# A transformer layer on one core: two of four token tiles normalised and transposed alone ahead of the first projections, the other two behind the context

**Profiler page.** How to read it: one execution, slowest core, us unless ns; L and a number is a source line. 1 busy time by engine, 2 the same in 40 slices (tenths; PEclk the granted TensorE clock), 3 DMA queues, 4 the chain that set the end, 5 groups by cost and what they waited for, 6 DMA issues and landing times.

```text
span 925.7 us, 11604 instructions
## 1 busy us (share of the span) xinstructions
PE 868.7 (94%) x4131; PEld 441.6 (48%) x4131; DVE 413.0 (45%) x758; ACT 257.0 (28%) x536; POOL 41.6 (4%) x70
## 2 busy tenths in 40 slices
PE   3999999799999999959999999999999999999996
PEld 2445645555666545544445444444444445434532
DVE  2117443767777713353434343433343334333435
ACT  3034222576566523211210121012111111111102
POOL 2101011000000001030000000000000000000002
PEclk9999999999999999959999999999999999999998
DMA  9985413400000170077999999999999999999993
GB/s 326 384 324 193 172 41 142 181 2 1 1 1 1 69 296 1 2 270 261 381 394 389 397 397 391 393 397 397 388 396 397 394 390 397 397 390 394 397 395 120
DMA packets 104584, 246.67 MB, mean 266 GB/s; under 512 B 5844, under 2 KB 6044, under 8 KB 104552
## 3 DMA queue, kind: packets, MB, share of 16 engines
q1 hardware_dynamic: 103712, 244.36, 70.3%
q0 software_dynamic: 528, 1.28, 0.5%
q10 hardware_dynamic: 312, 0.60, 0.2%
HBM read 244.13 MB, written 2.10 MB: 266 GB/s over the span
## 4 chain that ended last, share of the span: by engine, by line
PE 90%; DVE 4%; ACT 3%; issue 2%; DMA 1%; SPq 0%; POOL 0%; DVEq 0%; ACTq 0%
PE PS L847 24%; PE PS L905 12%; PE PS L598 6%; PE PS L739 6%; PE PS L513 5%; PE PS L691 4%; PE PS L835 4%; PE PS L816 3%; PE PS L817 3%; PE PS L836 3%; PE PS L675 3%; PE PS L463 2%; PE PS L826 2%; PE PS L656 2%; ACT Pb L1089 2%
## 5 line engine op out<-in xcount | busy, mean ns | idle before, releaser
L847 PE MATMUL PS<-slot,xT 128*64 128x512 f32 x1024 | 226.2, 594 | 1.1 <-DVE xT L1537 1.1
L847 PEld LDWEIGHTS PS<-slot,xT 128*64 128x64 f32 x1024 | 71.8, 137 | 143.5 <-issue 143.5
L1553 DVE TENSOR_TENSOR acc<-PS,acc 128x512 f32<-128x512 f32 x128 | 80.5, 680 | 99.7 <-PE PS L836 99.7
L905 PE MATMUL PS<-slot,hidT 128*64 128x512 f32 x512 | 116.7, 598 | 0.8 <-DVE hidT L1576 0.8
L905 PEld LDWEIGHTS PS<-slot,hidT 128*64 128x64 f32 x512 | 34.1, 136 | 64.3 <-issue 63.3
L1150 ACT ACTIVATE xg<-PS 128x512 f32<-128x512 f32 x16 | 9.6, 600 | 197.0 <-PE PS L817 197.0
L598 PE MATMUL PS<-win,hT 128*128 128x512 f32 (+1 forms) x160 | 57.7, 511 | 0.0
L1089 ACT ACTIVATE Pb<-PS,nm 128x768 f32<-128x768 f32 (+2 forms) x64 | 52.4, 819 | 19.2 <-DVE nm L1389 18.6
L835 PE MATMUL PS<-yH,MT 128*128 128x512 f32 x136 | 57.5, 423 | 0.0
L739 PE MATMUL PS<-wout,oT 128*128 128x512 f32 x128 | 56.5, 594 | 0.8 <-ACT oT L1067 0.8
L1359 DVE COPY PT<-PS 128x512 f32<-128x512 f32 (+2 forms) x64 | 37.8, 591 | 39.3 <-PE PS L677 38.8
(11 more groups left out here) (222 smaller groups left out, 1028.9 us busy)
## 6 DMA issues: line engine op xcount, KB each, us to landing
slot<-in_w_gate SPq DMA_DIRECT2D x128, 512.0 KB, 11.3
slot<-in_w_up SPq DMA_DIRECT2D x128, 512.0 KB, 11.4
slot<-in_w_down SPq DMA_DIRECT2D x64, 1024.0 KB, 13.3
mslot<-in_w_mod SPq DMA_DIRECT2D x12, 2048.0 KB, 10.3
win<-in_w_in SPq DMA_DIRECT2D x8, 768.0 KB, 15.6
wout<-in_w_out SPq DMA_DIRECT2D x1, 4096.0 KB, 12.9
xin<-in_x SPq DMA_DIRECT2D x2, 1024.0 KB, 6.7
x<-in_x SPq DMA_DIRECT2D x1, 2048.0 KB, 7.7
```

What stands on the lines that cost most here:

```text
L847: last = mm(PS[CAP * e:CAP * (e + 1), 3 + m, :], xT[:, k, CAP * e:CAP * (e + 1)], slot[j][:, e, k % 4, :], start=(k == 0), stop=(k == KD - 1))
L905: last = mm(PS[CAP * e:CAP * (e + 1), 6 + n, :], hidT[:, f, CAP * e:CAP * (e + 1)], down_slot(4 + f // 2)[:, e, f % 2, n * 512:(n + 1) * 512],
L1553: tt(a, PS[:, (5, 6, 7, 0, 1, 5, 6, 7)[s], :], a, ALU.add).then_inc(acc_added, 1)
```

**Timings so far.**

| what | value |
|---|---|
| time, median of 3 runs (range) | 926.53 us (925.37 to 926.88) |
| profiled execution, its own time | 927.49 us |
| span of that execution | 925.7 us |
| TensorE (PE) busy | 868.7 us, 94% |
| VectorE (DVE) busy | 413.0 us, 45% |
| ScalarE (ACT) busy | 257.0 us, 28% |
| mean DMA rate | 266 GB/s |
| chain that ended last, by engine | PE 90%, DVE 4%, ACT 3%, issue 2%, DMA 1% |

**Reference program.**

```python
mod_x = (silu(c) @ w_mod + b_mod)          # 6 parts of 1024: sh1, sc1, g1, sh2, sc2, g2
mod_c = (silu(c_ctx) @ w_mod + b_mod)
hx = rms_norm(x, attn_pre_norm) * (1 + sc1) + sh1        # 512 tokens
hc = rms_norm(ctx, attn_pre_norm) * (1 + csc1) + csh1    # 256 tokens
p  = h @ w_in                              # 1024 -> 1536: q, k, v of two groups of heads
# RoPE and norms of heads, windowed and global attention, w_out, residual
# then a mixture of 32 experts over the 512 tokens, residual
```

**Change tried.** Only tiles 0 and 1 of x are squared, scaled and transposed before the half sums, two k to a bank, and modulated by VectorE in `hT` as before. The first modulation chunk is computed ahead of these transposes. Tiles 2 and 3 are loaded behind the context; ScalarE squares them, VectorE scales them, TensorE transposes them inside the projection of tile 1, and ScalarE modulates them as it takes them out of PSUM. The constants come in two loads: identity, selectors and exponents first, on ScalarE's queue; tables and masks on SyncE's queue behind `win` 3. GpSimd's small loads wait for chunk 2 and for the second half of x.

```diff
-for _name, _width in (("ident", P), ("cos", NT * HD), ("sin", NT * HD), ("sel", 2 * 12),
-                      ("iota", CAP), ("rev", EPG), ("half", 8), ("prev", P), ("next", P), ("before", P)):
+for _name, _width in (("ident", P), ("sel", 2 * 12), ("half", 8), ("cos", NT * HD), ("sin", NT * HD),
+                      ("iota", CAP), ("rev", EPG), ("prev", P), ("next", P), ("before", P)):
...
-            load_x(1)
             load_mod(0)
             load_mod(2)
             load_w_in(range(0, KD // 2))
+            sp.dma_start(cst[:, CST_FIRST:], cst_dram[:, CST_FIRST:CST_KEPT]).then_inc(cst_rest_in, 16)
+            sp.dma_start(cst_raw[:, :], cst_dram[:, CST_KEPT:]).then_inc(cst_rest_in, 16)
             load_mod(1)
             load_mod(3)
             load_w_in(range(KD // 2, KD))
             sp.dma_start(xin[:, NT:, :], ctx_tok[0].rearrange("(t p) d -> p t d", p=P)).then_inc(ctx_in, 16)
+            load_x(1)
...
-            def x_transposes(ks):
-
-                pe.wait_ge(xn_ready, NT)
-                for k in ks:
-                    if k >= 6:
-                        pe.wait_ge(xta_out if k % 2 else xtx_out, 1)
-                    for ti in range(NT):
-                        last = tr(PS[:, k % 6, ti * P:(ti + 1) * P], xin[:, ti, k * P:(k + 1) * P], ident)
-                    last.then_inc(xt_done, 1)
+            def x_transposes(first, j, bank):
+
+                for k in (2 * j, 2 * j + 1):
+                    for n in range(2):
+                        a = k % 2 * 2 * P + n * P
+                        last = tr(PS[:, bank, a:a + P], xin[:, first + n, k * P:(k + 1) * P], ident)
+                last.then_inc(xt_done, 1)
...
-            x_transposes(range(0, KD // 2))
             pe.wait_ge(spad_ready, 2)
             pe.wait_ge(bmod_in, 16)
             mod_chunk(0)
-            x_transposes(range(KD // 2, KD))
+            pe.wait_ge(xn_ready, 2)
+            for j in (0, 1):
+                x_transposes(0, j, j)
             mod_spread(0)
+            for j in (2, 3):
+                x_transposes(0, j, j)
             mod_chunk(2)
             mod_spread(2)
...
                             if n == 2:
-                                if k == KD // 2:
-                                    pe.wait_ge(hTc_ready, KD)
+                                if k < KD // 2 + 3:
+                                    pe.wait_ge(xta_out, 2 + (6, 8, 4)[k - KD // 2])
                                 head_transposes(0, [k - KD // 2])
...
                         if n == 1:
                             ctx_transposes((3,))
+                            pe.wait_ge(xn_ready, 4)
+                            for j in (0, 1):
+                                pe.wait_ge(hTc_ready, 4 + 2 * j)
+                                x_transposes(2, j, 1 + j)
                             mod_spread(4)
                             mod_chunk(5)
+                            pe.wait_ge(hTc_ready, KD)
+                            x_transposes(2, 2, 0)
+                            pe.wait_ge(xta_out, 2 + 2)
+                            x_transposes(2, 3, 1)
...
+            act.wait_ge(x_in[1], 16)
+            for n in range(2):
+                in_squares(4 + n, 2 + n, xin[:, 0, :])
+
+            def x_out(j, bank):
+
+                act.wait_ge(xt_done, KD // 2 + j + 1)
+                for k in (2 * j, 2 * j + 1):
+                    fn(hT[:, k, 2 * P:SEQ], PS[:, bank, k % 2 * 2 * P:(k % 2 + 1) * 2 * P], ACT.Identity,
+                       bias=modcol[:, 0, 0, k:k + 1], scale=modcol[:, 1, 0, k:k + 1]).then_inc(xta_out, 1)
...
                 if t == 0:
                     ctx_out((3,))
+                    for j, bank in enumerate((1, 2, 0, 1)):
+                        x_out(j, bank)
...
-                    ts(hT[:, k, 0:SEQ], hT[:, k, 0:SEQ], modcol[:, 1, 0, k:k + 1], modcol[:, 0, 0, k:k + 1],
+                    ts(hT[:, k, 0:2 * P], hT[:, k, 0:2 * P], modcol[:, 1, 0, k:k + 1], modcol[:, 0, 0, k:k + 1],
...
+            dve.wait_ge(in_rstd, 3)
+            for ti in (2, 3):
+                ts(xin[:, ti, :], xin[:, ti, :], rstd[:, S_IN + ti:S_IN + ti + 1], None, ALU.mult).then_inc(xn_ready, 1)
```

More of the change, by code:

```diff
@@ L64 @@
 CST_KEPT = CST["prev"][0]
+CST_FIRST = CST["cos"][0]
 def shape_constants():
@@ L202, in backbone_layer @@
     cst = keep("cst", [P, CST_KEPT], F32)
-    cst_raw = at("cst_raw", [P, CST_WIDTH - CST_KEPT], F32, 148 * KB)
+    cst_raw = at("cst_raw", [P, CST_WIDTH - CST_KEPT], F32, 76 * KB)
     identb = keep("identb", [P, P], BF16)
@@ L252, in backbone_layer @@
         slot_used = [sem(f"slot_used{j}_{h}") for j in range(6) for h in range(2)]
-        (act_own, dve_own, pool_own, bf_ready, spad_zero, cols_done, spad_ready, ncol_ready, in_sq, in_rstd, xn_ready,
+        (cst_rest_in, dve_own, pool_own, bf_ready, spad_zero, cols_done, spad_ready, ncol_ready, in_sq, in_rstd, xn_ready,
          mod_done, modrow_ready, modx_done, modx_taken, xt_done, hTx_ready, hTc_ready, qkv_done,
          pn_ready, bsq_ready, brstd_ready, roped, high_ready, heads_ready, stk_t) = map(sem, (
-            "act_own", "dve_own", "pool_own", "bf_ready", "spad_zero", "cols_done", "spad_ready", "ncol_ready",
+            "cst_rest_in", "dve_own", "pool_own", "bf_ready", "spad_zero", "cols_done", "spad_ready", "ncol_ready",
             "in_sq", "in_rstd", "xn_ready", "mod_done", "modrow_ready", "modx_done", "modx_taken",
@@ L452, in _ @@
             pe.wait_ge(stage_in, 96)
-            pe.wait_ge(cst_in, 32)
+            pe.wait_ge(cst_in, 16)
             tr(PS[:, 7, 0:40], stage[:, :], ident[0:40, 0:40]).then_inc(cols_done, 1)
@@ L519, in _ @@
             mod_chunk(0)
-            x_transposes(range(KD // 2, KD))
+            pe.wait_ge(xn_ready, 2)
+            for j in (0, 1):
+                x_transposes(0, j, j)
             mod_spread(0)
+            for j in (2, 3):
+                x_transposes(0, j, j)
             mod_chunk(2)
             mod_spread(2)
-            pe.wait_ge(xtx_out, KD // 2)
-            pe.wait_ge(xta_out, KD // 2)
+            pe.wait_ge(xtx_out, 2)
+            pe.wait_ge(xta_out, 2)
             for k in range(KD // 2):
@@ L952, in _ @@
             fn = nc.scalar.activation
-            act.dma_start(cst[:, :], cst_dram[:, 0:CST_KEPT]).then_inc(cst_in, 16)
-            act.dma_start(cst_raw[:, :], cst_dram[:, CST_KEPT:]).then_inc(cst_in, 16)
+            act.dma_start(cst[:, 0:CST_FIRST], cst_dram[:, 0:CST_FIRST]).then_inc(cst_in, 16)
             act.wait_ge(row_zero, 1)
@@ L966, in mod_row, with in_squares @@
                 fn(modrow[0:98, :], PS[0:98, 6, :], ACT.Copy).then_inc(modrow_ready, 1)
[L968 to L979, removed]
+            def in_squares(done, ti, junk_row):
+                if done:
+                    act.wait_ge(in_sq, done)
+                fn(junk_row, xin[:, ti, :], ACT.Square, accum_out=ss[:, S_IN + ti:S_IN + ti + 1]).then_inc(in_sq, 1)
+            act.wait_ge(x_in[0], 16)
+            for ti in range(2):
+                in_squares(ti, ti, junk_in[:, :])
+            act.wait_ge(in_rstd, 1)
+            fn(xin[:, 1, :], xin[:, 1, :], ACT.Copy, scale=rstd[:, S_IN + 1:S_IN + 2]).then_inc(xn_ready, 1)
+            mod_row(0)
+            for j in (1, 3):
+                act.wait_ge(xt_done, j + 1)
+                fn(hT[:, 2 * j:2 * j + 2, 0:2 * P], PS[:, j, :].rearrange("p (k t) -> p k t", k=2), ACT.Copy
+                   ).then_inc(xta_out, 1)
             for i in MOD_TURN[1:]:
@@ L982, in _ @@
             act.wait_ge(ctx_in, 16)
[L983 to L987, removed]
+            act.wait_ge(xt_done, KD // 2)
+            for n in range(NC):
+                in_squares(2 + n, NT + n, xin[:, 0, :])
+            act.wait_ge(in_rstd, 2)
             for ti in range(NT, NT + NC):
                 fn(xin[:, ti, :], xin[:, ti, :], ACT.Copy, scale=rstd[:, S_IN + ti:S_IN + ti + 1]).then_inc(xc_ready, 1)
+            act.wait_ge(x_in[1], 16)
[6 more added lines that the diff above has]
+                       bias=modcol[:, 0, 0, k:k + 1], scale=modcol[:, 1, 0, k:k + 1]).then_inc(xta_out, 1)
             def ctx_out(pairs):
@@ L1208, in then @@
                 dve.wait_ge(dve_own, own[0])
[L1210 to L1216, removed]
             dve.wait_ge(spad_ready, 2)
@@ L1241, in _ @@
             dve.wait_ge(ncol_ready, 1)
[L1242 to L1247, removed]
+            dve.wait_ge(in_rstd, 1)
+            ts(xin[:, 0, :], xin[:, 0, :], rstd[:, S_IN:S_IN + 1], None, ALU.mult).then_inc(xn_ready, 1)
+            for j in (0, 2):
+                dve.wait_ge(xt_done, j + 1)
+                cp(hT[:, 2 * j:2 * j + 2, 0:2 * P], PS[:, j, :].rearrange("p (k t) -> p k t", k=2)).then_inc(xtx_out, 1)
             def modulate(ks):
                 for k in ks:
-                    ts(hT[:, k, 0:SEQ], hT[:, k, 0:SEQ], modcol[:, 1, 0, k:k + 1], modcol[:, 0, 0, k:k + 1],
```

(23 more changed lines are left out.)

**Predicted.** TensorE was taken to set the pace from the first projections on, behind a start-up chain. Starting 5.3 us earlier and repaying 1.75 us of transposes gave -3.6 us net: 922.9 us predicted, range 919.8 to 926.2.

**Effect.** Change in run time: -0.23%.

| what | before | after |
|---|---|---|
| time, median of 20 runs (range) | 926.37 us (925.29 to 928.38) | 924.47 us (922.39 to 926.36) |
| ratio, 95% interval | | 0.9977 (0.9969 to 0.9984) |
| profiled execution: its time, its span | 927.49, 925.7 us | 925.24, 923.3 us |
| mean granted clock of that execution | 0.985 | 0.982 |

The kernel is 1.9 us faster by medians (0.21%; the ratio of 0.9977 makes it 0.23%), and the interval leaves out 1. It answers to the earlier trace rows in its first part and to the first row in its last.

What follows compares the result with a forecast made beforehand.

Steps and rivals of the forecast that it cites:

- The bound: From the first wave of projections on, TensorE sets the pace, almost unbroken through matmuls from 29.13 us; ahead, a start-up chain.
- The start: Start-up chain: chunk and transposes to about 19 us, then second chunk through first modulate; projections at about 23.8, 5.3 earlier.
- What sets the start: First root (12.0 us) releases scaling, transposes near 14 us; chunk 0 weights behind 1.6 MB less data, about 4 us.
- The late transposes: Sixteen transposes return in the second tile's projection, where TensorE is busy, and cost 1.75 us.
- ScalarE, VectorE and the loads: Before head transposes: eight half-width evacuations, about half a microsecond each, fit; heads were done by 79.5 us; later weights land in time.
- The risk that was named: Tiles 2 and 3 landing 6 us late behind the context stall tile 0's heads: about 929 us; slower by over 0.2% 0.08.
- -5.3 + 1.75 = -3.6 us: Whole kernel: projections starting 5.3 us earlier, less 1.75 us for late transposes, give a net gain of 3.6 us.

Runs made afterwards that it cites:

- both filled kernels: Eighteen idle transposes in TensorE's two waits at the attention's entry: in the changed kernel 924.4 us, ratio 0.9962; in the kernel before 927.25 us, ratio 0.9995.

**Why the prediction was right, and the term that it left out.**

The main cause of the measured gain is that TensorE starts its projections 5.6 us earlier (23.51 us in place of 29.13), because fewer bytes lie ahead of the first modulation weights, TensorE takes these first and no longer waits for the scaled tiles (to 16.3 us before), and half the transposes are off the start. With only the loads put back the projections started at 26.39 us, so the load order is worth 2.9 us of the 5.6; the rest was not taken apart further. Of the 5.6 us, 1.9 are paid again by the same transposes later, and 1 to 2 us (an estimate from executions at equal clock, below) go into time at TensorE's lower clock: in the profiles 22.15 us from the first attention scores to the first use of the values in place of 20.77. So the measured time fell by 1.9 us (20 runs each) and by 2.3 in a second measurement.

- **The bound.** It was said that TensorE sets the pace from the first projections on. Right: the same projections follow back to back in both traces, and the third turn of them comes 3.88 us earlier, which is about the early start less the late transposes (5.62 - 1.89 = 3.73).
- **The start.** Half sums were expected at 23.8 us, 5.3 earlier; they came at 23.51, 5.62 earlier. The parts were nearly right too: chunk and transposes to 19 us (19.03), row, spread and first modulate 0.6, 1.1 and 0.4 us (0.60, 1.07, 0.42).
- **What sets the start.** It was said that the root of two tiles lets the transposes begin near 14 us. The root was done by 11.2 us, not 12.7, since the small vectors also came earlier, and it was not what was waited for: TensorE waited 4.41 us for the weights of chunk 0 until 11.92 us, and worked at them for 3.64 us where the next sixteen matmuls take 1.90, so transposes began at 15.56. Such a doubled time was put down to the granted clock; the granted-clock column reads 1.00 there before and after, so that cause is not shown. With the second half of x and all constants put back ahead of the weights, this chunk started at 15.89 us, 3.97 later, where the prediction had counted about 4.
- **The late transposes.** 1.75 us forecast, 1.89 measured. With each done twice the trace showed 3.65 us, three times 5.39, and the kernel with three times the late transposes took 3.3 us more by means (2.8 by medians) than the changed one beside it, so they are paid. With each done twice the time rose less than the 1.9 us forecast for it (ratio 0.9972 to the kernel before, as for the changed kernel on another chip).
- **ScalarE, VectorE and the loads.** It was said that the heads of tile 0 would be ready and the weights in time. Right: between 60 and 90 us TensorE is busy throughout, and the eight half-width evacuations took 1.93 us for four. The weights are in time by little: in the execution with three times the late transposes the clock did not fall in the half sums, and TensorE waited 0.41 us for chunk 1's weights, until 34.07 us.
- **The risk that was named.** A late context would have stalled the heads. The context came at 50.18 us in place of 57.40, so it did not arise.
- **The step that failed** is the last one of the sum, "-5.3 + 1.75 = -3.6 us", taken as the gain of the whole kernel. It held as far as 86 us (-3.9) and up to the first scores (-3.9), but the sum took all that follows as unchanged. From 170 to 180 us the same instructions ran at the lower clock for about 3.4 us (granted clock 0.90 and 0.76 in the two halves, 1.00 before), and the lead fell to 2.5. With idle transposes put into TensorE's two waits there, the clock stayed at 1.00 and the stretch took 20.78 us again; the lead stayed at 3.5 us. In time this shows less sharply: that kernel took 0.9962 of the kernel before on the same chip, where the unfilled one took 0.9972 and 0.9977 in two other measurements, with intervals that overlap. Beside each other on one chip, executions at the same mean clock differed by 3.6 to 4.5 us (one or two of the changed kernel at each clock), while the mean clock was 0.9834 after and 0.9858 before. So the gain was 1.9 us where 3.6 were forecast, and the forecast 922.9 us was missed by 1.6 us (924.47 measured), by a term that it did not have.

What stays open: how much of the early start the new order of TensorE's work (weights first) and the two tiles fewer give each, since no kernel has one alone; how often the entry of the attention falls to the lower clock over many executions, since only one execution of each run has a trace; and how much of the loss lies at the other lulls. The start has one in both kernels (the half sums' first 24 records took 12.23 us in both profiles, 10.54 in the one with the loads back), and so has the entry of the experts, where the mean clock from 380 to 430 us is 0.80 in both. That entry moved the lead over the kernel before as well, by +0.1 us in the changed kernel, -0.4 with the waits filled and +1.0 with the loads back.

**What to carry to other kernels.**

When a start is shortened by moving work behind it, the gain is the earlier start less the moved work wherever TensorE is busy without a break; read both from the rows and count both in full up to the next wait. Ask which load the first instruction waits for, since taking bytes from ahead of that one was worth 4 us here at that instruction, and 2.9 us at the first projections. For changes of 0.2 to 0.5% of a kernel, list the lulls of TensorE that come later: shifting them can turn the lower clock on or off, for more than a microsecond each, so compare executions at equal mean clock and not one profile with another.

**What was not expected of the hardware.**

- The stretch from the first scores to the first values has two lengths and nothing between: 20.77 to 20.78 us in the kernel before, in both filled kernels, with the loads back and with the late transposes doubled; 22.12 to 22.15 us in both profiles of the changed kernel and in the one with the late transposes tripled. The instructions and waits at its entry are the same in all unfilled ones; only the time at which it starts differs (170.9 to 174.8 us).
- Work added to TensorE's busiest stretch did not always show in the time: sixteen more transposes took 1.75 us of the trace, and the kernel's ratio stayed at 0.9972. At equal mean clock about 1 us of it shows, against the changed kernel on another chip.
- The executions of the changed kernel with the loads put back lay in two groups over 2 us apart (923.8 to 924.5 us, and 926.9 to 928.9), with mean clocks of 0.988 and 0.983 to 0.985.
